# A gated linear recurrence: first factors, norm and last outputs of each head at other places in the order of work

### What does this kernel compute?

```python
def group_rms(o):
    of = o.astype(jnp.float32)
    return of * lax.rsqrt(jnp.mean(of * of, axis=-1, keepdims=True) + LN_EPS)

def hgrn2_chunked(q, k, v, log_f, s0):
    ...
    def step(S, xs):
        qi, ki, vi, gi = xs
        b = jnp.cumsum(gi, axis=2)
        inter = jnp.einsum('bhtk,bhkv->bhtv', qi * jnp.exp(b), S)
        diff = b[:, :, :, None, :] - b[:, :, None, :, :]
        decay = jnp.exp(jnp.where(causal, diff, -jnp.inf))
        att = jnp.sum(qi[:, :, :, None, :] * ki[:, :, None, :, :] * decay, axis=-1)
        intra = jnp.einsum('bhts,bhsv->bhtv', att, vi)
        b_last = b[:, :, -1:, :]
        S_new = jnp.exp(b_last[:, :, 0, :])[..., None] * S + jnp.einsum('bhsk,bhsv->bhkv', ki * jnp.exp(b_last - b), vi)
        return S_new.astype(S.dtype), inter + intra
...
    qa = jax.nn.silu(aq).reshape(B, T, A_HEADS, A_DK)
    log_f = jnp.logaddexp(jnp.log(lb), jnp.log1p(-lb) + jax.nn.log_sigmoid(af.astype(jnp.float32)))
    ka = -jnp.expm1(log_f)
...
    ya = (group_rms(oa).reshape(B, T, A_WIDTH) * a_norm_g).astype(x.dtype) * jax.nn.silu(az)
```

### What was edited?

The lists of items have new orders, and two items are new: Z is the last chunk's output, taken out of R7, and Q is the square of the norm. F now belongs to head h at the end of iteration h. N stands after the first product of an iteration and takes the head before the last one (in iteration 4 also the last head, at the end). The square and what follows it go into `AS[h % 2]["bk"]` instead of `SGA`. For heads 0 to 2, one of the three products with ones writes to a part of bank 2 that was not used. SyncE loads both halves of a unit before `head_out`, and the second unit of gate weights before `head_out(2)`. The wait for earlier products moves from the iteration's start to R0.

```diff
         if h == 4:
-            plan = "F G0 G1 R0 G2 R1 G3 R2 G4 R3 G5 R4 G6 S R5 G7 R6 G8 O R7 G9 G10 G11 N".split()
-            return [(x[0], int(x[1:] or 0)) for x in plan]
-        plan = "F P0 P1 R0 P2 R1 P3 P4 R2 P5 R3 P6 P7 R4 P8 S R5 P9 R6 O P10 R7 P11 N".split()
-        return [(x[0], int(x[1:] or 0)) for x in plan
-                if (x[0] == "P" and h < 4 and not (h % 2 == 0 and x == "P11")) or (x[0] != "P" and h > 0)]
+            plan = "G0 N G1 R0 G2 R1 G3 R2 G4 R3 G5 R4 G6 S R5 G7 R6 G8 O R7 G9 Z Q G10 G11 N"
+        elif h % 2:
+            plan = "P0 N P1 R0 P2 R1 P3 P4 R2 P5 R3 P6 P7 R4 P8 S R5 P9 R6 P10 O R7 P11 Z F Q"
+        else:
+            plan = "P0 N P1 R0 P2 R1 P3 P4 R2 P5 R3 P6 R4 P7 S R5 P8 R6 P9 O R7 P10 Z F Q"
+        items, norm = [], h - 2
+        for x in plan.split():
+            if x == "N":
+                if norm >= 0:
+                    items.append((x, norm))
+                norm += 1
+            elif x[0] in "PGF" or h:
+                items.append((x[0], int(x[1:] or 0)))
+        return items
...
             load_unit(U_A + 2 * h)
-            load_half(U_A + 2 * h + 1, 0)
+            load_unit(U_A + 2 * h + 1)
             if h >= 2:
                 head_out(h - 2)
-            load_half(U_A + 2 * h + 1, 1)
         load_unit(U_G)
+        load_unit(U_G + 1)
         head_out(2)
-        load_unit(U_G + 1)
...
                 if kind == "F":
-                    differences(h - 1, 0)
-                    if h == 4:
-                        split_unit(U_G + 1)
+                    differences(h, 0)
+                if kind == "G" and i == 0:
+                    split_unit(U_G + 1)
...
+            if c == 0 and h:
+                pe.wait_ge(e("rms_ready"), h)
             nc.tensor.transpose(ps[:, 2, 0:P], XQ[:, q % 2, 8, cc], ID).then_inc(e("kot_full"), 1)
...
         def a_norm(h):
-            for c in range(3):
+            sq = AS[h % 2]["bk"]
+            pe.wait_ge(e("sq_ready"), h + 1)
+            if h < 3:
+                pe.wait_ge(e("kot_ready"), 8 * h + 8)
+                mm(ps[:, 2, P:P + CH], lhsT=ONES, rhs=sq[:, 2 * CH:TC], start=True, stop=True)
+            for c in range(2 if h < 3 else 3):
                 b = pf.acquire(pe)
-                if c == 0:
-                    pe.wait_ge(e("sq_ready"), h + 1)
-                mm(ps[:, 3 + b, 0:CH], lhsT=ONES, rhs=SGA[:, CH * c:CH * c + CH], start=True, stop=True).then_inc(pf.full, 1)
+                mm(ps[:, 3 + b, 0:CH], lhsT=ONES, rhs=sq[:, CH * c:CH * c + CH], start=True, stop=True).then_inc(pf.full, 1)
...
         for h in range(5):
-            if h:
-
-                pe.wait_ge(pq.free, projected[h - 1][0])
-                pe.wait_ge(pf.free, projected[h - 1][1])
...
                 elif kind == "R":
+                    if i == 0:
+                        pe.wait_ge(pq.free, projected[h - 1][0])
+                        pe.wait_ge(pf.free, projected[h - 1][1])
                     a_levels(h - 1, i)
                     if i:
                         a_output(h - 1, i - 1)
-                    if i == 7:
-                        a_output(h - 1, 7)
+                elif kind == "Z":
+                    a_output(h - 1, 7)
                 elif kind == "N":
-                    a_norm(h - 1)
+                    a_norm(i)
...
         def a_gate(i):
             if i == 0:
+                act.wait_ge(e("chunk_full"), 24)
+            elif i == 3:
                 act.wait_ge(e("ya_done"), 3)
...
+        def a_square(h):
+
+            act.wait_ge(e("ot_ready"), h + 1)
+            st(A(AS[h % 2]["bk"], OT, ACT.Square), e("sq_ready"))
+
         def a_norm(h):
 
-            act.wait_ge(e("ot_ready"), h + 1)
-            if h in (0, 2):
-                act.wait_ge(pq.free, a_product(h + 1, 11) + 1)
-            elif h == 1:
-                act.wait_ge(e("a_lf"), 3)
-            st(A(SGA, OT, ACT.Square), e("sq_ready"))
-
+            sq = AS[h % 2]["bk"]
             for c in range(3):
-                b = pf.take(act)
-                st(A(SGA[:, CH * c:CH * c + CH], ps[:, 3 + b, 0:CH], ACT.Ln, bias=G[:, GEPS:GEPS + 1], scale=0.25 / P), pf.free)
-
-            st(A(SGA, SGA, ACT.Exp, scale=-0.5), e("rms_ready"))
+                if c < 2 or h == 3:
+                    b = pf.take(act)
+                    src, free = ps[:, 3 + b, 0:CH], pf.free
+                else:
+                    src, free = ps[:, 2, P:P + CH], None
+                st(A(sq[:, CH * c:CH * c + CH], src, ACT.Ln, bias=G[:, GEPS:GEPS + 1], scale=0.25 / P), free)
+
+            st(A(sq, sq, ACT.Exp, scale=-0.5), e("rms_ready"))
...
                 elif kind == "F":
-                    a_exps(h - 1, 0)
+                    a_exps(h, 0)
...
+                elif kind == "Q":
+                    a_square(h - 1)
                 elif kind == "N":
-                    a_norm(h - 1)
+                    a_norm(i)
...
                 elif kind == "F":
-                    a_factors(h - 1, 0)
+                    a_factors(h, 0)
...
-                    if i == 7:
-                        a_chunk(h - 1, 7)
-                        st.mark(e("ot_ready"))
+                elif kind == "Z":
+                    a_chunk(h - 1, 7)
+                    st.mark(e("ot_ready"))
                 elif kind == "N":
-                    a_norm(h - 1)
+                    a_norm(i)
```

More of the change, by code:

```diff
@@ L1840, in a_group @@
                     act.wait_ge(e("a_lf"), h + 1 if i else h)
-                if i == 0 and h >= 2:
-                    act.wait_ge(e("ya_done"), h - 1)
                 st(A(SGA[:, cc], ps[:, n % 2, 0:CH], ACT.Tanh, scale=0.5), e("sg_ready"))
@@ L2381, in a_norm @@
             v.wait_ge(e("rms_ready"), h + 1)
-            st(tt(OT, OT, SGA, MUL), e("ya_done"))
+            st(tt(OT, OT, AS[h % 2]["bk"], MUL), e("ya_done"))
         for h in range(5):
```

### What did one profiled run look like?

One profiled execution on the slowest core, in us unless ns is written; L12 is line 12 of the kernel. 1 busy time (PEld: TensorE's weight loads), 2 busy tenths in 40 slices (PEclk: granted clock), 3 DMA queues, 4 the chain that ended last, 5 costly groups with the idle time before them and its releaser, 6 DMA issues. The chain is left out here.

```text
span 1931.7 us, 30119 instructions
## 1 busy us (share of the span) xinstructions
PE 1674.0 (87%) x11718; PEld 1480.8 (77%) x11718; DVE 956.4 (50%) x1621; ACT 560.4 (29%) x1111; POOL 482.3 (25%) x468
## 2 busy tenths in 40 slices
PE   7899978988886999999898977979778986999797
PEld 3789965666665788888797976969677975899697
DVE  0650466666550222332221594849453365568576
ACT  0312125544431222323111442425231356100000
POOL 2022101000010221211202672737263212124400
PEclk9999959999988999999998987979888997999899
DMA  8401140000005444433233101111021101444322
GB/s 301 140 12 45 23 101 1 1 2 1 2 10 125 124 122 118 112 110 92 70 110 122 41 26 42 48 36 42 24 77 56 48 24 45 155 152 145 133 78 77
DMA packets 166848, 144.57 MB, mean 75 GB/s; under 512 B 55318, under 2 KB 156722, under 8 KB 165810
## 3 DMA queue, kind: packets, MB, share of 16 engines
q1 hardware_dynamic: 157714, 128.90, 22.3%
q10 hardware_dynamic: 8992, 13.74, 2.0%
HBM read 117.32 MB, written 29.40 MB: 76 GB/s over the span
## 5 line engine op out<-in xcount | busy, mean ns | idle before, releaser
L1019 PE MATMUL ps<-w_hi,h_hi 128*128 128x256 f32 x792 | 228.8, 289 | 19.1 <-DVE h_lo L2482 13.7
L1019 PE MATMUL ps<-h_hi,w_hi 128*128 128x344 f32 x648 | 221.9, 342 | 9.7 <-issue 3.0
L1019 PE MATMUL ps<-w_lo,h_hi 128*128 128x256 f32 x792 | 224.5, 283 | 0.0
L1019 PE MATMUL ps<-w_hi,h_lo 128*128 128x256 f32 x792 | 224.2, 283 | 0.0
L1019 PE MATMUL ps<-h_lo,w_hi 128*128 128x344 f32 x648 | 215.3, 332 | 0.0
L1019 PE MATMUL ps<-h_hi,w_lo 128*128 128x344 f32 x648 | 214.7, 331 | 0.0
L1019 PEld LDWEIGHTS ps<-w_hi,h_hi 128*128 128x128 f32 x792 | 151.5, 191 | 20.6 <-issue 14.5
L1019 PE MATMUL ps<-h_hi,wg_hi 128*128 128x344 f32 x432 | 146.7, 340 | 14.9 <-ACT gate_stage L1762 13.6
L901 POOL CAST w_hi<-w_raw 128x1024 fp32r<-128x1024 f32 (+1 forms) x50 | 53.9, 1078 | 405.3 <-DMA w_raw<-in_w_in 176.0
L1019 PEld LDWEIGHTS ps<-w_lo,h_hi 128*128 128x128 f32 x792 | 151.5, 191 | 0.0
L1019 PEld LDWEIGHTS ps<-w_hi,h_lo 128*128 128x128 f32 x792 | 151.5, 191 | 0.0
(11 more groups left out here) (433 smaller groups left out, 3588.2 us busy)
## 6 DMA issues: line engine op xcount, KB each, us to landing
w_raw<-in_w_in SPq DMA_DIRECT2D x46, 512.0 KB, 5.1
sgm<-gate_spill SPq DMA_DIRECT2D x22, 516.0 KB, 6.1
gate_spill<-gate_stage ACTq DMA_DIRECT2D x54, 172.0 KB, 2.5
w_raw<-in_w_in SPq DMA_DIRECT2D x34, 256.0 KB, 3.6
adw<-in_ada_w SPq DMA_DIRECT2D x8, 1024.0 KB, 11.2
pgc<-in_cache_nsa_kv SPq DMA_DIRECT2D x128, 64.0 KB, 2.4
pg<-in_cache_nsa_kv SPq DMA_DIRECT2D x64, 128.0 KB
w_raw<-in_w_branch SPq DMA_DIRECT2D x12, 512.0 KB, 5.0
```

Source lines behind the costliest of these rows:

```text
L1019: last = mm(out, lhsT=l, rhs=r, start=(i == 0 and j == 0), stop=(i == n - 1 and j == 2))
```

### How long did it take before?

| what | value |
|---|---|
| median of 3 runs | 1936.98 us |
| profiled execution, its own time | 1933.48 us |
| its span in the trace | 1931.7 us |
| TensorE busy in the span | 1674.0 us, 87% |
| VectorE, ScalarE, GpSimd busy | 956.4, 560.4, 482.3 us |
| mean granted TensorE clock | 0.93 of full speed |
| recurrence in the trace | about 1080 to 1500 us |

### Faster or slower?

The kernel now needs 3.6% less time.

The changed kernel takes 1867.27 us (median of 4 runs, 1860.75 to 1868.31) against 1937.05 us before (4 runs). The ratio is 0.9638, 95% interval 0.9610 to 0.9665: 69.8 us less. The profiled executions took 1868.31 us (span 1866.5) and 1933.48 us (span 1931.7).

What follows compares the result with a forecast made beforehand. TensorE was taken to bound the recurrence, idling about 80 us. Holes worth 12 + 11 + 14 + 3 + 12 - 8 = 44 us plus 8 of clock made 52 us: 1885 us, range 1862 to 1915.

Steps and rivals of the forecast that it cites:

- The last output and the samples' outputs, behind a product each: At each head's end: a product of 3.7 to 7 us now covers TensorE's roughly 3 us waits, freeing some 12 and 11 us.
- The norm: Normalization: following a product and using three banks removes 13.8 us of waits; 2 us per head, 8 in all, come back.
- The first factors ahead of the norm: At each head's first level: the factors no longer follow the norm, worth about 3 us.
- One wait of 12.5 us among the levels: GpSimd sat 8.65 us for weights loaded after the head's store; loading them before it removes the wait, counted as 12 us.
- The other 20 us of the levels stay: Among the levels: the other 20 us of TensorE's idle time there remain unchanged.
- Fewer holes should return some 8 us more: TensorE's granted clock, 0.90 over one head: fewer holes should return some 8 us beyond the idle time.
- The way to slower: Norm holds VectorE 6.17 us ahead of next head's sums; 65 us return against 52, giving 1950 us; slower 0.05.
- The sum of the holes: Recurrence: the idle-time terms, 12 + 11 + 14 + 3 + 12 - 8, add to 44 us before the clock.

### Why was the prediction right, and where its terms were off?

The main cause is shown: TensorE stood still at the end of every head, and these holes were paid twice. From the first levels of head 0 to the last norm, its time without work fell by 33.3 us (77.2 to 43.9) and the same 1992 matmuls took 24.4 us less, at a granted clock of 0.94 in place of 0.87: 57.7 of the 65.2 us between the two profiled spans (medians: 69.8). The largest part is the last output and the samples' outputs behind a product each: with these alone put back the kernel took 1910.82 us, 43.5 more; moved alone in the kernel before, they brought 37.3 us, 28.7 of them in that stretch.

- **Forecast 1885 us, 1862 to 1915; measured 1867.27.** Direction and range held; the middle was 18 us too high.
- **The last output and the samples' outputs, behind a product each, forecast at 12 and 11 us.** Their idle time fell by 9.7 and 9.4 us. Right in mechanism, close in size.
- **The norm, forecast at 14 us less 8 that comes back because the square queues behind the first factors.** It does queue there, and 6.1 us of the norm's wait are left, 4.7 of them for the square. So 7.7 us came, against 6 forecast.
- **The first factors ahead of the norm, forecast at 3 us in the sum.** In the step from before to after, the levels' wait of that kind fell from 3.5 to 1.9. But with the norm and the first factors alone put back, it was 18.2 us: behind the norm, the factors would have held TensorE much longer in the changed kernel. The row of the kernel before did not show that.
- **One wait of 12.5 us among the levels, put down to the order of loads.** Right: the wait is gone, and with the old order alone put back GpSimd waited 22.59 us for those weights and TensorE 19.22 for the levels; the kernel took 1888.63 us, 21.4 more, 13.8 of them in the recurrence. (That is more than the old kernel lost there, as the store now waits for a later norm.)
- **"The other 20 us of the levels stay".** This step failed. They became 30.1 us: the waits in heads 1 and 2 grew from 2.94 to 8.59 and from 2.95 to 7.35. In head 1 the change did it itself: in the even iterations its list moves a projection, P7, from before the levels of a head's fifth chunk (R4) to behind them. VectorE's factors and scan make the way from R2's levels to R4's 21.0 us long, before and after; TensorE's work in it fell from 17.81 to 12.13 us, and the wait grew by 5.65. In every kernel tried with that list it is 8.58 or 8.59 us, in both with the old list 2.94. In head 2, seven multiplications on VectorE took 10.52 us where they had taken 6.96; why is open. The sum of the holes was therefore 33 and not 44 us.
- **"Fewer holes should return some 8 us more", of clock.** The mechanism was right, the term mis-sized by a factor of three: 24.4 us in the stretch. The forecast took one head's mean clock of 0.90 and no price per hole. That this is the clock, and not a companion of the waits, was shown with the outputs in their old places: ten matmuls whose results nobody reads, in each of a head's two waits, left the time without work at 61.6 us (62.2 without them) and took the kernel's own matmuls from 315.7 to 291.9 us.
- **The way to slower**, VectorE held by the norm ahead of the next head's sums, did not come: its wait for the norm's exponential was 2.23 us at the boundary shown, where it had been 6.17.

The two errors have opposite signs, 11 us too much for the holes and 16 too little for the clock. With the 7.5 us outside the stretch that the sum did not have, they make the 13 us by which the spans' difference (65.2) exceeds the forecast 52; the other 5 us lie between the profiled executions and the medians. That the errors offset each other is luck: with the holes as forecast and the clock as measured, the time would have been some 11 us lower, about 1857 us, below the range.

The parts do not add: putting back outputs, norm with first factors, and load order costs 43.5, 32.9 and 21.4 us, 97.8 in all, where the whole change brought 69.8 (in the stretch alone 43.3, 23.8 and 13.8, 80.9 against 57.7). One reason shows in the rows: with the norm and the first factors put back, TensorE waited 18.2 us for factors, and only 3.5 in the kernel before, where it came later to them.

The Trainium skill's page "TensorE: Matmul & The Clock Gate" (Part 1) says that the array runs at 1.2 or 2.4 GHz by how busy it has lately been, and is slow by default. The trace agrees in what it can show: behind a wait of 3.14 us the samples' 16 matmuls took 3.54 us, and 1.84 us in the changed kernel, where no wait stood before them.

### What carries over to other kernels?

Price a hole in a dense stage of TensorE twice: its own length, and the instructions behind it at the half clock. Here, holes of 1.5 to 3.5 us worth 18.3 us in all cost another 25.0. The second price need not grow with the hole: with the load put back behind the store, one wait of 19.22 us came with matmuls only 1.4 us slower. When holes are filled with work that was due anyway, look at the place that this work leaves. If another engine sets the step there (two events at the same distance in both traces), the step stays as long and a wait takes the work's place: here 21.0 us, and 5.65 us of wait. And a load queued behind a store that waits for results is as late as those results.

### What had not been expected of the hardware

Matmuls whose results nobody reads, put into waits that stay, made the program faster: 1922.34 us against 1937.53 with 32 of them per head in the old kernel, and in the stretch of the recurrence 24.4 us less with 20 of them per head in the kernel with its outputs back in their old places. The start of the recurrence also moved between kernels that do the same work ahead of it, from 1093.24 to 1103.24 us; effects under 10 us are better read in their own stretch than from the whole time.
